# Picking place and block of both assignments in one product and one sum, with the slot products released pair by pair

### Which function is being tuned?

```python
e_logits = e_all[rows, g_idx]
top_v, top_i = lax.top_k(e_logits, TOP_K)
e_w = jax.nn.softmax(top_v, axis=-1)
weights = (g_w * e_w).reshape(-1)
expert_ids = (g_idx[:, None] * EXPERTS_PER_GROUP + top_i.astype(jnp.int32)).reshape(-1)
y = expert_dispatch(xf, expert_ids, weights, w_gate, w_up, w_down)
...
order = jnp.argsort(expert_ids)
e_sorted = expert_ids[order]
counts = jnp.zeros((N_EXPERTS,), jnp.int32).at[expert_ids].add(1)
padded = (counts + MOE_BLOCK - 1) // MOE_BLOCK * MOE_BLOCK
...
dest = pad_starts[e_sorted] + rank
slot_tok = jnp.full((n_slots,), N, jnp.int32).at[dest].set(token_ids[order])
...
def run_block(args):
    xb, e = args
    hid = jax.nn.silu(xb @ w_gate[e]) * (xb @ w_up[e])
    return hid @ w_down[e]
```

### What does the change do?

The two assignments become the halves of one tile `assigns`, `place` and `blockof` those of `values`. One product of these, each repeated along the other's axis (128 x 512 elements), and one sum over the experts (to 128 x 16) take the place of four products (128 x 128) and four sums (to 128 x 4). Each of the eight one-hots of blocks now raises `one_hots`, and TensorE waits before each of the eight slot products for its own pair, no more for all. GpSimd waits for the last, as before. Tiles of the route's scratch memory that would reach over element 4096 lie behind element 4608.

```diff
@@ -651,13 +651,15 @@
                            ("masked", (T, 4, 8)), ("elogits", (T, 8)), ("top1", (T,)), ("first1", (T, 8)), ("mark1", (T,)),
                            ("hot1", (T, 8)), ("rest", (T, 8)), ("top2", (T,)), ("first2", (T, 8)), ("mark2", (T,)),
                            ("hot2", (T, 8)), ("gap", (T,)), ("gapexp", (T,)), ("total", (T,)), ("share", (T,)),
-                           ("assign1", (T, 32)), ("assign2", (T, 32)), ("assigned", (T + 1, 32)), ("rank", (T, 32)),
+                           ("assigns", (2, T * 32)), ("assigned", (T + 1, 32)), ("rank", (T, 32)),
                            ("count", (32,)), ("nblocks", (32,)), ("upto", (32,)), ("first", (32,)), ("over", (T, 32)),
-                           ("place", (T, 32)), ("blockof", (T, 32)), ("picked", (T, 32)), ("places_of", (2, T)),
-                           ("blocks_of", (2, T)), ("places", (2 * T, P)), ("blocks", (2 * T, TABLE)), ("empty", (TABLE,)),
+                           ("values", (2, T * 32)), ("picked", (2, 2, T * 32)), ("picks", (2, 2, T)),
+                           ("places", (2 * T, P)), ("blocks", (2 * T, TABLE)), ("empty", (TABLE,)),
                            ("target", (TABLE,)), ("source", (TABLE,)), ("past", (MORE_BLOCKS, 32)), ("expert", (MORE_BLOCKS,)),
                            ("pairs", (1,))):
             size = math.prod(dims)
+            if at < 4096 + S and at + size > 4096:
+                at = 4096 + S
             v = SCR[:, at:at + size]
             if len(dims) == 2:
                 v = v.rearrange("p (a b) -> p a b", a=dims[0])
@@ -665,7 +667,10 @@
                 v = v.rearrange("p (a b c) -> p a b c", a=dims[0], b=dims[1])
             ROUTE[name] = v
             at += size
-        assert at <= 4096
+        assert at <= 6144
+        for pair, names in (("assigns", ("assign1", "assign2")), ("values", ("place", "blockof"))):
+            for n, name in enumerate(names):
+                ROUTE[name] = ROUTE[pair][:, n, :].rearrange("p (t n) -> p t n", t=T)
         ROUTE["by_feature"] = SCR[:, 4096:4096 + S]
 
         def RT(name):
@@ -1260,8 +1265,8 @@
 
                     f_slots = f0 + 3 + KD // 2
                     free_wait(pe, f_slots)
-                    pe.wait_ge(one_hots, layer + 1)
                     for j in range(2 * T):
+                        pe.wait_ge(one_hots, 2 * T * layer + j + 1)
                         last = pe.matmul(bank(f_slots)[:, 0:TABLE], RT("places")[:, j, :], RT("blocks")[:, j, :], start=j == 0, stop=j == 2 * T - 1)
                     fill_done(last, f_slots)
 
@@ -1963,7 +1968,7 @@
                 if stage.kind == "experts":
                     s = blocks[layer]
                     pool.wait_ge(xn_stored, 16 * T * (layer + 1))
-                    pool.wait_ge(one_hots, layer + 1)
+                    pool.wait_ge(one_hots, 2 * T * (layer + 1))
                     settle(pool.memset(XG, 0.0))
 
                     def gather(rows=ROWS_IN[:, 0:1]):
@@ -2315,17 +2320,15 @@
                     settle(dve.tensor_tensor(RT("blockof"), RT("over"), RT("first").unsqueeze(1).to_broadcast([P, T, EXPERTS]), ALU.add))
                     settle(dve.scalar_tensor_tensor(RT("blockof"), RT("over"), 0.5, RT("blockof"), ALU.is_gt, ALU.mult))
                     settle(dve.tensor_tensor(RT("blockof"), RT("blockof"), const("iota")[:, 0:EXPERTS].unsqueeze(1).to_broadcast([P, T, EXPERTS]), ALU.add))
-                    for j in range(2):
-                        for of, value in (("places_of", "place"), ("blocks_of", "blockof")):
-                            settle(dve.tensor_tensor(RT("picked"), RT(f"assign{j + 1}"), RT(value), ALU.mult))
-                            settle(dve.reduce_sum(RT(of)[:, j, :], RT("picked"), AX))
+                    settle(dve.tensor_tensor(RT("picked"), RT("assigns").unsqueeze(2).to_broadcast([P, 2, 2, T * EXPERTS]),
+                                             RT("values").unsqueeze(1).to_broadcast([P, 2, 2, T * EXPERTS]), ALU.mult))
+                    settle(dve.reduce_sum(RT("picks").rearrange("p j v t -> p (j v t)"), RT("picked").rearrange("p j v (t n) -> p (j v t) n", n=EXPERTS), AX))
                     for t in range(T):
                         for j in range(2):
                             dve.tensor_scalar(RT("places")[:, 2 * t + j, :].rearrange("p (h s) -> p h s", h=2), const("iota").unsqueeze(1).to_broadcast([P, 2, ROWS]),
-                                              RT("places_of")[:, j, t:t + 1], None, ALU.is_equal)
-                            last = dve.tensor_scalar(RT("blocks")[:, 2 * t + j, :], const("iota")[:, 0:TABLE], RT("blocks_of")[:, j, t:t + 1],
-                                                     const("row_id")[:, 2 * t + j:2 * t + j + 1], ALU.is_equal, ALU.mult)
-                    last.then_inc(one_hots, 1)
+                                              RT("picks")[:, j, 0, t:t + 1], None, ALU.is_equal)
+                            dve.tensor_scalar(RT("blocks")[:, 2 * t + j, :], const("iota")[:, 0:TABLE], RT("picks")[:, j, 1, t:t + 1],
+                                              const("row_id")[:, 2 * t + j:2 * t + j + 1], ALU.is_equal, ALU.mult).then_inc(one_hots, 1)
 
                     upto, past, pairs = RT("upto")[0:1, :], RT("past")[0:1], RT("pairs")[0:1, :]
                     settle(dve.tensor_tensor(past, upto.unsqueeze(1).to_broadcast([1, MORE_BLOCKS, EXPERTS]),
```

### What did one profiled run look like?

One profiled execution on the slowest core, in us unless ns is written; L12 is line 12 of the kernel. 1 busy time (PEld: TensorE's weight loads), 2 busy tenths in 40 slices (PEclk: granted clock), 3 DMA queues, 4 the chain that ended last, 5 costly groups with the idle time before them and its releaser, 6 DMA issues.

```text
span 2638.2 us, 34590 instructions
## 1 busy us (share of the span) xinstructions
PE 2262.7 (86%) x12932; PEld 1477.3 (56%) x12932; DVE 1091.4 (41%) x1953; ACT 591.2 (22%) x1157; POOL 292.3 (11%) x518
## 2 busy tenths in 40 slices
PE   4998686898977679996988887775998999999997
PEld 2874374453433368653554443343787765787764
DVE  2237744333333342654323233335327615227614
ACT  3114521000000031541000000003336214336213
POOL 0000111212121110000212122112000000000000
PEclk9999897999999989998999999997999799999799
DMA  6247827999999832115999999995211021121021
GB/s 243 96 154 312 344 100 312 420 420 420 419 420 420 354 138 98 64 80 227 368 420 419 419 419 419 420 419 225 78 71 64 1 112 42 64 85 65 1 80 40
DMA packets 132190, 611.73 MB, mean 232 GB/s; under 512 B 28164, under 2 KB 28198, under 8 KB 72314
## 3 DMA queue, kind: packets, MB, share of 16 engines
q1 hardware_dynamic: 117552, 591.28, 55.7%
q0 software_dynamic: 11456, 16.88, 1.8%
q10 hardware_dynamic: 3088, 2.27, 0.3%
HBM read 604.00 MB, written 26.26 MB: 239 GB/s over the span
## 4 chain that ended last, share of the span: by engine, by line
PE 60%; DMA 24%; DVE 10%; issue 2%; ACT 2%; ACTq 1%; SPq 1%; POOL 0%; DVEq 0%; POOLq 0%
DMA normed_by_feature<-in_expert_w_up 15%; PE banks L1292 9%; PE banks L1084 8%; PE banks L1086 8%; PE banks L1085 8%; DMA weight_ring<-in_expert_w_gate 6%; PE banks L1227 4%; PE banks L1310 4%; PE banks L1112 2%; DVE normed_by_token L2186 2%; PE banks L1459 1%; PE banks L1011 1%; DMA weight_ring<-in_sb_w_in 1%; PE banks L1273 1%; PE banks L1320 1%
## 5 line engine op out<-in xcount | busy, mean ns | idle before, releaser
L1292 PE MATMUL banks<-weight_ring,scratch 128*64 128x256 f32 x3264 | 386.8, 385 | 85.8 <-DMA weight_ring<-in_expert_w_gate 51.9
L1292 PEld LDWEIGHTS banks<-weight_ring,scratch 128*64 128x64 f32 x3264 | 228.6, 138 | 267.0 <-DMA weight_ring<-in_expert_w_gate 78.7
L1084 PE MATMUL banks<-weight_ring_rounded,scratch_rounded 128*128 128x512 f32 x704 | 278.7, 396 | 10.2 <-DVE ormed_by_feature_rounded L2047 3.6
L1086 PE MATMUL banks<-weight_ring_rounded,scratch_rounded 128*128 128x512 f32 x704 | 275.2, 391 | 0.0
L1085 PE MATMUL banks<-weight_ring_rounded,ormed_by_feature_rounded 128*128 128x512 f32 x704 | 275.0, 391 | 0.0
L2034 DVE TENSOR_TENSOR weight_ring_rounded<-weight_ring,weight_ring_rounded 128x4096 fp32r<-128x4096 f32 x26 | 115.0, 4425 | 231.5 <-ACT weight_ring_rounded L1558 231.5
L2372 DVE TENSOR_SCALAR scratch<-scratch 128x256 f32<-128x256 f32 x68 | 20.0, 294 | 347.5 <-ACT scratch L1754 347.5
L1084 PEld LDWEIGHTS banks<-weight_ring_rounded,scratch_rounded 128*128 128x128 f32 x704 | 132.8, 189 | 46.0 <-issue 11.6
L1754 ACT ACTIVATE scratch<-banks 128x256 f32<-128x256 f32 x68 | 26.1, 385 | 574.6 <-PE banks L1292 574.6
L1292 PE MATMUL banks<-normed_by_feature,scratch 128*64 128x256 f32 x1088 | 129.4, 383 | 29.5 <-DMA normed_by_feature<-in_expert_w_up 29.5
L1086 PEld LDWEIGHTS banks<-weight_ring_rounded,scratch_rounded 128*128 128x128 f32 x704 | 132.7, 189 | 28.1
(11 more groups left out here) (356 smaller groups left out, 3428.6 us busy)
## 6 DMA issues: line engine op xcount, KB each, us to landing
weight_ring<-in_expert_w_gate SPq DMA_DIRECT2D x136, 1024.0 KB, 26.2
weight_ring<-in_expert_w_up SPq DMA_DIRECT2D x68, 1024.0 KB, 27.0
weight_ring<-in_expert_w_down SPq DMA_DIRECT2D x68, 1024.0 KB, 27.8
normed_by_feature<-in_expert_w_up SPq DMA_DIRECT2D x68, 1024.0 KB, 27.8
normed_by_token<-in_expert_w_down SPq DMA_DIRECT2D x68, 1024.0 KB, 27.3
weight_ring<-in_ada_w SPq DMA_DIRECT2D x20, 2048.0 KB, 12.4
weight_ring<-in_w_in SPq DMA_DIRECT2D x12, 2048.0 KB, 8.2
weight_ring<-in_diff_w_in SPq DMA_DIRECT2D x6, 2048.0 KB, 8.9
```

Source lines behind the costliest of these rows:

```text
L1084: pe.matmul(out_ap, left_high, right_high, start=i == 0, stop=False)
L1086: last = pe.matmul(out_ap, left_high, right_low, start=False, stop=i == KD - 1)
L1292: last = pe.matmul(PS[ROWS * half:ROWS * (half + 1), 1 + n // 2, 0:HIDDEN // 2], XGT[:, j, h, :], w[:, j, HIDDEN // 2 * half:HIDDEN // 2 * ...
```

### What were the times without the change?

| what | before |
|---|---|
| median of 3 runs | 2645.24 us (2644.32 to 2647.06) |
| profiled execution, own time | 2640.27 us |
| its span in the profile | 2638.2 us |
| PE busy | 2262.7 us (86%) |
| DVE busy | 1091.4 us (41%), 1953 instructions |
| ACT, POOL busy | 591.2 us, 292.3 us |
| DMA | 611.73 MB, mean 232 GB/s |
| chain that ended last | PE 60%, DMA 24%, DVE 10% |

### What happened to the run time?

The edit hardly moved the run time (-0.19%).

| what | before | after |
|---|---|---|
| median of 14 runs each, taken side by side | 2644.57 us (2639.93 to 2648.36) | 2639.27 us (2636.12 to 2641.04) |
| ratio after to before | | 0.9981, 95% interval 0.9974 to 0.9988 |
| profiled execution, own time | 2640.27 us | 2636.12 us |
| its span | 2638.2 us | 2634.1 us |
| DVE busy, instructions | 1091.4 us, 1953 | 1088.8 us, 1941 |

The change took 5.0 us off by the ratio (interval 3.2 to 6.9 us), 5.3 us by the medians: 0.19%. The forecast was 5.2 us less; the time of 2639.27 us lies in its range.

The account below looks back on a forecast made before the run. VectorE's chain of small instructions was taken to set the time where the change acts. Terms of 1.16 and 1.42 us make 2.58 us a layer, 5.2 us in two, giving 2640.1 us, range 2637.8 to 2643.3 us.

Parts of the forecast that it names:

- The pick: Route on VectorE, each layer: four products and four sums, 2.59 us, become one product and one sum, 1.43 us; 1.16 us less.
- The release by pairs: Slot products start about 3 us earlier against the one-hots; VectorE's 1.47 us idle before reading their bank goes, but for 0.05 us.
- an even earlier bank: Slot bank full still earlier than VectorE's read needs, by about 1.7 us, which is worth nothing.
- the pace of the one-hots: VectorE takes 0.44 us a pair, slot products 0.45 us each, so TensorE trails by little over one product.
- The increments: Strongest slower way: block one-hots lose overlap, 1.6 us a layer, doubled repeats add 1.4 us; 2646.1 us; slower has chance 0.04.
- The shift through the loop: Experts' loop, held by its loads, keeps each microsecond of an earlier first gather to its end.

### Why was the prediction right, and the term that it left out?

The main cause of the measured outcome, 5.0 us less (3.2 to 6.9), is that the chain of small VectorE instructions in the route, which sets when the first rows of the experts are gathered, got 2.58 us shorter in layer 0 and 2.57 us in layer 1. The gather started 14.93 and 14.81 us after the scan over the experts before, 12.35 and 12.24 us after it with the change. Twice 2.58 us are the 5.2 us forecast.

**The pick.** The forecast said that four products and four sums, 2.59 us, become one product and one sum of 1.43 us, by the durations of other instructions of that size. They took 0.692 and 0.685 us, 1.45 us with the gaps; the sum to 128x16 is 0.011 us longer than the 0.674 us of the sum to 1x16 that stood for it. With this part alone the gather started 1.16 us sooner and the kernel took 2.4 us less by its ratio (0 to 4.8). The instruction that stood for the product has one operand repeated (each value over 64 rows); the residual sum, whose operands are not repeated, takes 692 ns as well. So the repeats of both operands cost nothing more. From the groups of the kernel before:

```profile
L2229 DVE TENSOR_TENSOR residual<-residual,scratch 128x512 f32<-128x512 f32 x16 | 11.1, 692 | 0.5
```

Four times the elements cost 692 against 292 ns. By these two that is 1.04 ns for each element and some 159 ns for each instruction (an estimate), and the one product pays the latter once instead of four times. The Trainium skill, "VectorE: DVE Perf Modes", section "The TRN2 errata", has a formula for an fp32 tensor_tensor add, exact there at 512 and 2048 elements per partition: the elements plus 151, over 0.96 GHz. An estimate by that is 691 ns for 512 elements and 291 ns for 128, and this case's multiplications agree with 692 and 292.

**The release by pairs.** The forecast said that VectorE's wait of 1.47 us before it reads the slot bank goes, and that an even earlier bank is worth nothing. TensorE now ends 1.6 us before VectorE comes to read, which was forecast as 1.7 us, and the wait is 0. With this part alone the gather started 1.44 us sooner and the kernel took 3.7 us less (1.3 to 6.1). The forecast read the pace of the one-hots as 0.44 us a pair, by the time to the start of TensorE; that holds the tail of the last one, and from pair to pair it is 0.41 us (414.13 to 417.03 us in seven steps). TensorE at 0.45 us is thus the slower of the two by a little more: it ended 0.88 us after the last one-hot (418.21 less 417.33), about two products and not little over one, which changed nothing.

**The increments.** The forecast named one way to a slower time: a semaphore increment on each block one-hot ends the overlap of neighbouring instructions, and the repeated operands double the product and the sum. Neither happened: seven steps from pair to pair took 2.90 us with the increments and 2.88 us (415.50 to 418.38) without, and the product and the sum kept their 0.69 us.

**The shift through the loop.** The forecast let each microsecond of an earlier gather pass to the end of the loop. From the first block's first product with the down weights to the last of the loop this holds in seven traces, of the kernels before and after and five variants: 472.4 to 473.7 us in layer 0, 533.6 to 534.6 us in layer 1, whether the gather came 2.6 us sooner or 5.2 us later. With the pick done three times, 10.4 us on the chain, the kernel took 8.5 us more (5.3 to 11.9), so a loop that takes up half of a shift (5.2 us more) falls just outside the interval and goes against the equal stretches of the traces; one that takes up a tenth could not be told by the times.

**The term left out.** Between the gather and that product lie the first block's 64 products with the gate and up weights, at the low clock at first, and the forecast gave them a fixed length. In the two traces they took 8.55 and 8.74 us before and 9.90 and 9.28 us after, since the clock stayed at 0.50 for longer; so 1.89 us of the 5.15 gained on the chain were given back in that profiled execution. (Its span is 4.1 us shorter, but part of that is scatter elsewhere, as ahead of the scan of layer 0, which came 0.22 us earlier.) Loads wait for the parts of the weight ring that these products free: the second pair of the loop's loads in layer 0 was issued 1.56 us earlier in the span, while the first of these products had started 2.92 us earlier. That TensorE has its slot products behind it sooner is not needed for such lengths. With one product and sum alone, where TensorE's order and distances from slot products to the first block are those of before, they took 8.83 and 9.60 us, and with the pick done three times, 9.11 and 9.94 us. With ten products of filling in the idle time ahead of them they took 7.13 and 10.08 us in the two layers of one execution of the kernel after, and 8.46 and 8.75 us in one of the kernel before. So this length varied by 3 us over the seven traces, and by 1.4 us (8.55 to 9.94) over the five without filling, with the point at which the clock rose. The kernel before has the shortest of those five in either layer. As each kernel left one trace, it is not shown how much of this is scatter from run to run and how much belongs to the kernel. The Trainium skill, "TensorE: Matmul & The Clock Gate", Part 1, says that how many products of one kernel run at the low clock differs from run to run. No two traces here are of one kernel; the nearest to it are the two layers of one execution with filling, 7.13 and 10.08 us for the same 64 products. Over 14 runs each the medians differ by 5.3 us, which agrees with the 5.2 us of the chain. That the forecast was met this closely is in part luck: the interval of 3.2 to 6.9 us would also hold the 3.3 us that are left if the loss of the profiled execution came every time.

**What stays open.** Whether the change also lengthens this stretch on the mean, by anything up to those 1.9 us, can't be told from an interval of 3.2 to 6.9 us. Nor did the filling products test it, since the clock had fallen again before the 64 products in three of four layers. They took 2.8 us off the medians of the kernel after (2639.27 and 2636.48 us, not timed side by side) and 2.2 us off those of the kernel before, where the interval of the ratio, 0.9985 to 1.0003, holds no gain as well; whether that is a gain at all is not known.

### What carries over to other kernels?

Where a chain of small dependent instructions sets the time, add it up instruction by instruction from the rows, find the one wait in it, and forecast both: here two terms of 1.16 and 1.42 us a layer came out at 1.16 and 1.44. Where the reader of a result has another task to finish first, the producer need only be released early enough to be done by then: here the slot bank was full 1.6 us before VectorE came to it, and those 1.6 us bought nothing. When the gain is a few microseconds, align traces at an instruction that both have in common, and compare stretch by stretch: the difference of two spans (4.1 us here) holds the scatter of stretches that the change has no part in, such as the 5.1 us by which seven executions differed before they came to the common instruction in layer 0.

### What did the runs show of the hardware?

The kernel with the change and ten filling products ahead of the first block shows this in layer 1. The granted clock of TensorE rose from 0.50 to 1.00 during these products. It was at 1.00 during the four transposes (0.74 us of work from 1250.72 us), at 0.96 in the 0.8 us after them and back at 0.50 at 1252.30 us, after 0.8 us of idling (they end at 1251.46 us), just before the 64 products it was meant for, which start at 1253.06 us. Work placed ahead of a gap of 1.6 us did not keep the clock across it there, nor in either layer of the kernel without the change and with the same filling; in layer 0 of the kernel with the change and the filling, across the same gap, the 64 products ran at 1.00 from their start (7.13 us).
